# Turning the expert gather round: one-hot as the stationary side, rows copied out and transposed

### Which function is being tuned?

```python
def _moe(x, w_rg, w_re, w_gate, w_up, w_down):
    ...
    slot_tok = jnp.full((n_slots,), T, jnp.int32).at[dest].set(stok)
    slot_w = jnp.zeros((n_slots,), jnp.float32).at[dest].set(sw)
    ...
    xb = x_pad[slot_tok].reshape(n_blocks, EXPERT_BLOCK, D)

    def expert_block(args):
        xs, e = args
        h = jax.nn.silu(xs @ w_gate[e]) * (xs @ w_up[e])
        return h @ w_down[e]

    yb = lax.map(expert_block, (xb, block_expert)).reshape(n_slots, D)
    yb = yb * slot_w[:, None].astype(yb.dtype)
    out = jnp.zeros((T + 1, D), yb.dtype).at[slot_tok].add(yb)[:T]
```

### What does the change do?

The gather is issued with the one-hot as the stationary side and `X` as the moving side, 512 features at a time: 8 matmuls that leave rows (slots on partitions) in banks 0 and 1. ScalarE and VectorE copy the two banks to `xrows`. After the down products of the same group, TensorE transposes `xrows` in eight blocks of 128 features into banks 0 and 1, and the copies to `xgT` follow as before. For the first group and the first spill group the transposes come right behind the gather.

```diff
+        xrows = R2[:, 3 * D:4 * D]
...
 # TensorE, rows(path, m)
                 pe.wait_ge(path.xgT_a, m + 1)
                 pe.wait_ge(path.xgT_d, m + 1)
+                for half in range(2):
+                    for t in range(TT):
+                        last = nc.tensor.matmul(PB[:, half, :], oh[:, t, :], X[:, t, 512 * half:512 * (half + 1)], start=t == 0, stop=t == TT - 1)
+                    last.then_inc(path.xg[half], 1)
+
+            def rows_transposed(path, m):
+
+                pe.wait_ge(path.xrow_a, m + 1)
+                pe.wait_ge(path.xrow_d, m + 1)
                 for k in range(KC):
-                    for t in range(TT):
-                        last = nc.tensor.matmul(PB[:, k // 4, (k % 4) * P:(k % 4 + 1) * P],
-                                                X[:, t, :].rearrange("p (i k) -> p k i", k=KC)[:, k, :], oh[:, t, :],
-                                                start=t == 0, stop=t == TT - 1)
+                    last = nc.tensor.transpose(PB[:, k // 4, (k % 4) * P:(k % 4 + 1) * P],
+                                               xrows.rearrange("p (i k) -> p k i", k=KC)[:, k, :], ident)
                 last.then_inc(path.xg_T, 1)
...
 # TensorE, experts(path, m), behind the down products
                     last.then_inc(signal, 1)
+                if more:
+                    rows_transposed(path, m + 1)
...
 # ScalarE
             def rows(path, m):
+                act.wait_ge(path.xg[0], m + 1)
+                nc.scalar.copy(xrows[:, 0:512], PB[:, 0, :]).then_inc(path.xrow_a, 1)
+
+            def rows_transposed(path, m):
                 act.wait_ge(path.xg_T, m + 1)
                 nc.scalar.copy(xgT[:, 0:512], PB[:, 0, :]).then_inc(path.xgT_a, 1)
...
 # ScalarE, experts, behind the two copies to ysb
                 nc.scalar.copy(ysb[:, 512:D], PB[:, 5, :]).then_inc(path.y[1], 1)
+                if more:
+                    rows_transposed(path, m + 1)
...
 # VectorE
             def rows(path, m):
+                dve.wait_ge(path.xg[1], m + 1)
+                V.tensor_copy(xrows[:, 512:D], PB[:, 1, :]).then_inc(path.xrow_d, 1)
+
+            def rows_transposed(path, m):
                 dve.wait_ge(path.xg_T, m + 1)
                 V.tensor_copy(xgT[:, 512:D], PB[:, 1, :]).then_inc(path.xgT_d, 1)
...
 # VectorE, experts, ahead of the adds of the weighted sums
                 if more:
                     rows(path, m + 1)
+                    rows_transposed(path, m + 1)
```

More of the change, by code:

```diff
@@ L382, in __init__ @@
                 self.oh_step = sem(f"{name}_oh_step")
+                self.xg = [sem(f"{name}_xg{i}") for i in range(2)]
                 self.xg_T = sem(f"{name}_xg_T")
+                self.xrow_a, self.xrow_d = sem(f"{name}_xrow_a"), sem(f"{name}_xrow_d")
                 self.xgT_a, self.xgT_d = sem(f"{name}_xgT_a"), sem(f"{name}_xgT_d")
@@ L886, in _ @@
                 rows(main, 0)
+                rows_transposed(main, 0)
                 with pe.Fori(0, EG - 1) as g:
@@ L893, in _ @@
                     rows(spill, 0)
+                    rows_transposed(spill, 0)
                     first = pe.value_load(meta[0:1, 34:35], min_val=0, max_val=SG - 1)
```

### What does the profiler show before the change?

The page is one execution under the profiler, slowest core; times in us unless marked ns, Lnnn a source line. Parts: engine busy times, 40 slices in busy tenths (PEclk is TensorE's granted clock), DMA queues, the critical chain, the costliest instruction groups (busy, mean ns, idle before and its releaser), DMA issues.

```text
span 2030.9 us, 37680 instructions
## 1 busy us (share of the span) xinstructions
PE 1838.4 (91%) x15144; PEld 1293.2 (64%) x15144; DVE 864.7 (43%) x2221; ACT 337.0 (17%) x792; POOL 40.4 (2%) x50
## 2 busy tenths in 40 slices
PE   7999997799999999998699999869999999999994
PEld 5645764766767767674464576567676776766572
DVE  2335644434344343445323555343443534434425
ACT  1333321100010000001133332110000001000002
POOL 0000000000000000000200000000000000000002
PEclk9999798799999999999799979979999999999997
DMA  7103033379879789784220303238887888879661
GB/s 250 42 0 145 1 146 145 123 306 365 363 315 365 314 359 368 312 365 186 76 75 0 145 1 145 114 123 323 347 367 312 361 349 332 361 317 357 241 264 51
DMA packets 98562, 463.68 MB, mean 228 GB/s; under 512 B 12080, under 2 KB 14132, under 8 KB 64192
## 3 DMA queue, kind: packets, MB, share of 16 engines
q1 hardware_dynamic: 98496, 462.79, 57.3%
HBM read 460.67 MB, written 2.10 MB: 228 GB/s over the span
## 4 chain that ended last, share of the span: by engine, by line
PE 82%; DVE 13%; issue 2%; ACT 2%; DMA 0%; DVEq 0%; SPq 0%; ACTq 0%
PE PB L577 26%; PE PB L630 13%; PE PB L671 8%; PE PB L598 7%; PE PB L620 6%; PE PB L686 5%; PE PB L852 5%; DVE R L1186 3%; PE PB L820 2%; PE PB L835 2%; DVE R L1189 1%; PE PB L785 1%; PE PB L606 1%; DVE R L1208 1%; PE PB L742 1%
## 5 line engine op out<-in xcount | busy, mean ns | idle before, releaser
L577 PE MATMUL PB<-R,X 128*128 128x128 f32 x2176 | 527.0, 410 | 72.6 <-DVE R L1192 71.6
L577 PEld LDWEIGHTS PB<-R,X 128*128 128x128 f32 x2176 | 521.5, 336 | 81.1 <-issue 81.1
L1231 DVE TENSOR_TENSOR XT<-XT,PB 128x512 f32<-128x512 f32 x272 | 187.1, 688 | 191.5 <-PE PB L630 191.5
L630 PE MATMUL PB<-R 128*128 128x512 f32 x544 | 261.9, 619 | 0.0
L598 PE MATMUL PB<-ring,R 128*32 128x128 f32 x8576 | 256.8, 275 | 4.1 <-DVE R L1197 3.4
L598 PEld LDWEIGHTS PB<-ring,R 128*32 128x32 f32 x8576 | 230.7, 110 | 41.7 <-issue 41.5
L1197 DVE COPY R<-PB 128x512 f32<-128x512 f32 x34 | 23.5, 692 | 440.7 <-PE PB L577 440.7
L630 PEld LDWEIGHTS PB<-R 128*128 128x128 f32 x544 | 83.7, 188 | 178.6 <-DVE XT L1231 133.7
L671 PE MATMUL PB<-ring,XT 128*128 128x260 f32 (+2 forms) x512 | 157.9, 471 | 1.0 <-DVE vecT L1251 1.0
L671 PEld LDWEIGHTS PB<-ring,XT 128*128 128x128 f32 x512 | 97.9, 192 | 60.0 <-issue 51.6
L620 PE MATMUL PB<-ring,R 128*32 128x512 f32 x1072 | 125.5, 601 | 6.0 <-issue 4.0
(11 more groups left out here) (230 smaller groups left out, 1387.7 us busy)
## 6 DMA issues: line engine op xcount, KB each, us to landing
ring<-in_w_gate SPq DMA_DIRECT2D x132, 1024.0 KB, 10.0
ring<-in_w_up SPq DMA_DIRECT2D x132, 1024.0 KB, 12.0
ring<-in_w_down SPq DMA_DIRECT2D x132, 1024.0 KB, 9.0
ring<-in_w_in SPq DMA_DIRECT2D x6, 2048.0 KB, 8.7
ring<-in_w_out SPq DMA_DIRECT2D x4, 2048.0 KB, 10.4
ring<-in_w_in SPq DMA_DIRECT2D x2, 2080.0 KB, 14.0
ring<-in_w_in SPq DMA_DIRECT2D x2, 1664.0 KB, 8.6
X<-in_x SPq DMA_DIRECT2D x4, 512.0 KB, 7.0
```

Source lines behind the costliest of these rows:

```text
L577: last = nc.tensor.matmul(PB[:, k // 4, (k % 4) * P:(k % 4 + 1) * P], X[:, t, :].rearrange("p (i k) -> p k i", k=KC)[:, k, :], oh[:, t, :] ...
L630: nc.tensor.matmul(PB[:, 6 + half, :], WT[:, t * P:(t + 1) * P], ysb[:, 512 * half:512 * (half + 1)], start=True, stop=True).then_inc(path ...
L1231: V.tensor_tensor(a, a, PB[:, 6 + half, :], ALU.add).then_inc(path.added[half], 1)
```

### How fast was the old version?

| | before |
|---|---|
| device time, median of 3 runs | 2040.6 us (2033.78 to 2044.19) |
| span of the profiled execution | 2030.9 us |
| TensorE matmul busy | 1838.4 us, 91% |
| TensorE weight load busy | 1293.2 us, 64% |
| VectorE busy | 864.7 us, 43% |
| ScalarE busy | 337.0 us, 17% |
| share of the chain that ended last | PE 82%, L577 alone 26% |
| moved by DMA over the span | 463.68 MB, mean 228 GB/s |
| a load of `w_gate`, `w_up` or `w_down` | 132 of each, 1024.0 KB, 10.0, 12.0 and 9.0 us to landing |

### What happened to the run time?

Change in run time: -11.5%.

The kernel after takes 1804.3 us (median of 4 runs, 1797.9 to 1806.8) beside 2037.2 us before (median of 4, 2032.7 to 2044.2): a ratio of 0.885 with a 95% interval of 0.882 to 0.888. It is 233 us faster, and 6 us outside the predicted range, on the fast side. The gather is L580 now, the transposes L588, the down products L630, the weighted sums L642 and the gate and up products L608.

A forecast was written before the change was run, and what follows sets the result against it. Weight transfers were to replace TensorE as the expert loop's bound, saving 92 us a layer (55 at 370 GB/s); with 13 us from exposed gathers, 70 to 105 a layer, about 180 in two: 1,860 us, range 1,810 to 1,920.

The forecast's parts named there:

- step 3: Expert loop: turns from TensorE's to the DMA's bound, 12.58 MB a group at about 400 GB/s, 31.5 us per group.
- Step 1: New gather on TensorE: eight matmuls 512 wide at 0.44 us each, 3.5 us instead of 15.51 us.
- Step 2: TensorE's round in the expert loop, taken alone: falls from 36.6 to 26.3 us, with 1.7 us for the transposes.
- step 5: Exposed first and spill gathers of a layer: from about 16 to 7 us each, spill counted half, 13 us saved.
- Step 4: Added copies of rows: hidden under 3.6 us of down products, the second pair under the weighted sums that VectorE paces.
- strongest way to slower: TensorE, waiting for weights, is granted clock 0.6, not 0.95: round 40 us, time about 2,140 us; slower given 0.03.

### Why was the prediction wrong?

The direction and the turn from TensorE to the transfers were right, and the time missed the range: predicted 1,860 us (1,810 to 1,920), measured 1804.3. What put it outside is the rate of the transfers, taken as 370 to 400 GB/s, where the loop moved 418 (step 3); two other steps had errors that the time hardly shows.

**The main cause of the outcome is the stride of the gather's read.** The old gather took every eighth f32 word of X as its stationary side, in 64 instructions of 128 columns: 15.5 us for each group of experts. The new one reads X contiguously in 16 instructions of 512 columns and leaves the stride to eight transposes: 7.1 + 1.16 us. With the old form kept and only the blocks of X made contiguous (another order of features), its 64 instructions took 7.38 us and the kernel 1796.8 us. With the new form kept and the same stride put on its streamed side, its 16 instructions took 14.9 us and the kernel 2051.1 us. Orientation, width and the number of weight loads thus give next to nothing here; what pays is that X is read contiguously. The stride that is left stands in the eight transposes, where it hardly counts: 1.16 us with it and 1.09 without.

The Trainium skill has a rule for such reads in "Advanced Engine Details and Errata", section "SBUF Cachelines": at least two hits on a line of 16 bytes are needed to absorb the access latency, and a different line at each access is penalised. Every eighth f32 word is 32 bytes on, so each access has another line, and the trace agrees, with 7.38 against 15.51 us. It agrees only faintly on the transposes, with 1.09 against 1.16 us. Other strides were not run.

**Step 1, the new gather's cost, was wrong by half.** I priced eight matmuls at 0.44 us, 3.5 us; it took 7.1. The pace was right (246.0 / 544 = 0.45 us), the count was not: the 0.44 had been worked out by dividing busy time by the trace's instructions, and an f32 matmul is two of them. The old rows showed it: 64 instructions for a gather whose loops make 8 times 4 matmuls. The stride is a second oversight: 0.24 us for 128 columns is over twice the pace of the projection's 0.44 us for 512, and I took it for the price of the shape, where the shape without the stride takes 0.115 us. Of the 12.0 us that I expected the gather to lose, the stride is 8.1, and most of the rest is the miscount. So the direction came out right without its cause having been named.

**Step 2, TensorE's own round, was therefore wrong too**: predicted 26.3 us, measured 29.04. The miscounted gather adds 3.6 us to my figure, and the transposes take 0.5 off it (1.16 us, where I had 1.7); that makes 29.4, 0.3 too much. That hardly showed in the time, because the next bound lies just above it. The transfers' bound forgives it: with 3.4 us of the gather taken away, near the round that I had priced, the kernel took 1794.7 us, only 10 less.

**Step 3, that the loop turns to the transfers, held, but its rate was mis-sized, and this is the step that put the time outside the range.** I scaled the 343 GB/s of a round before, at a DMA share of 0.86, to 400 GB/s, and then let half of the weight lie on 370 in case that full share was not reached. The rate at a full queue is 418 GB/s, at a share that the profile gives as 1.02, so the share can't be scaled to 1.00. The round is 30.1 us, not 31.5, and ten of the fourteen rounds of a layer run at TensorE's 29.04 us on the lead. For 186 MB a layer, 418 instead of 400 is 20 us, 40 in all; the discount for the missing share was another 30 or so. These two bring 1,860 to about 1,790. Smaller terms took the rest back, among them 6.9 us more in the stages outside the experts and first gathers that gave 8.7 us and not 18 (step 5). The Trainium skill's page "DMA: Bandwidth & Descriptors", section "Specifications", has a fabric ceiling of 435 GB/s, with which the trace agrees, at 418; its limit of about 358 GB/s from memory for one core is the rate of a memory divided by its two cores, and here, where one core alone runs, it is exceeded by 60, and the measurement decides.

**Step 4, that the new copies and hand-offs cost nothing, held.** The added copies of rows lie under the down products, the second pair under the weighted sums: the sums take 7.60 us with the transposes ahead of them and took 7.70 without.

**Step 5, the exposed gathers, was roughly sized and wrongly placed.** I counted an exposed first gather and an exposed spill gather for each layer, each shortened from about 16 to 7 us, the spill's counted half. The traces have 34 gathers: 16 in layer 1, which spills nothing, and 18 in layer 2, which spills two groups. From the start of the first gather to the first gate and up product it was 16.7 us in both layers before and 11.7 and 13.0 after, so 5.0 and 3.7 us were gained and not 9. TensorE's granted clock was 0.83 and 0.67 in these two gathers, and they took 8.52 and 9.86 us and not 7.1; the old first gathers, at 0.80 and 0.82, took 15.53 us, as long as in the loop. The stretches up to the first down products gave 14.9 and 12.1 us, for they hold the gather of group 1 as well.

**The strongest way to slower did not come.** TensorE's granted clock was to fall once it waits for weights. It was 0.95 in a round before, with the dip inside the strided gather itself, and is 1.00 in the late rounds after, where TensorE waits for weights; it was 1.00 also with 3.4 us of the gather left out, at 23.9 us busy in 30.1.

### What carries over to other kernels?

Before a matmul group is rebuilt, compare its pace for each column with a contiguous group of the same shape; if it is about twice, look at the access pattern of both operands first, since a layout in which the blocks are contiguous may give the whole gain with no copy and no transpose. Divide busy time by matmuls of the source, not by instructions of the trace, whenever the type is f32. And work out the next bound from a stretch in which it is really full, as scaling a share up from 0.86 understated it by 4.5%, and that was worth 40 us of this forecast.

### What did the runs show of the hardware?

- A stride of 8 f32 words costs nearly the same on either side of an f32 matmul: 64 x 128 columns of stationary side went from 7.38 to 15.51 us, 16 x 512 columns of moving side from 7.1 to 14.92 us, about 1 ns for each strided column in both. I had expected it on the stationary side alone.
- The eight transposes pay only 0.07 us for it together. Their weight loads do grow, from 140 to 193 ns each, beside 195 to 336 ns in the gather's f32 matmuls; most of it is hidden.
- The granted clock was 0.95 in the rounds with a strided gather (before, and with the stride on the moving side), though TensorE is busy for 34.8 of 36.6 and 35.0 of 36.8 us there. It was 1.00 in every contiguous round that was looked at, also at about the same length with the gather computed twice (34.08 busy of 35.90 us). In a round before, the clock falls to 0.50, 1.2 GHz, about 1.4 us into the gather, which follows 1.8 us of idle time, and is back at 1.00, 2.4 GHz, before the gather is half done. With the stride on the moving side it does the same. Why is open.
- The lower clock isn't what makes the strided gather slow. The windows below are of the gather before alone: eight of its matmul instructions in 1.5 us at 0.50, and eight in 1.5 us at 1.00. The contiguous gather does slow down with the clock: 7.11 us at 1.00 in the loop, 8.52 at 0.83 and 9.86 at 0.67 at the head of the two layers.
- Loads of 1,024 KB pieces from memory held 418 GB/s for hundreds of microseconds, and TensorE's round did not change with it: 29.04 us at 418 and at 361 GB/s.

```profile
core 0: us, PE busy (x) PEld busy (x), PEclk, DMA share, GB/s
874.00:875.50 1.50, 1.50 (x8) 1.50 (x8) 0.50 1.02 431
878.50:880.00 1.50, 1.50 (x8) 1.50 (x8) 1.00 1.02 431
```
